# Delta rule's query, key and value projections as three fp32r products, with the weights split by GpSimd

## What was changed

The three projections of the delta rule become three fp32r products each. GpSimd rounds and subtracts XT once, and then the three weights, chunk by chunk: a rounding of 512 columns and two subtractions of 256 columns. The loads of the first two weights are issued ahead of the loads of the pairs 1 to 3; the third comes in slot 0, and its high parts use slot 1. The 8 columns move to a tile of their own, z to slot 3, and the gates' slots change places. Some semaphores of earlier stages are merged into shared ones.

```diff
+        MIX_X = (halves(13348, KC, S), halves(15396, KC, S))
+        MIX_FOURS = [view(XT2R[:].rearrange("p a b -> p (a b)"), 4, 512), view(XSR[:].rearrange("p a b -> p (a b)"), 4, 512)]
+        MIX_ARENA = [halves(9252, 4, 512), halves(11300, 4, 512)]
+        MIX_SLOT = [view(SLOTR[1][:, 2048 * q:2048 * q + 2048], 4, 512) for q in range(2)]
+        MIX_WEIGHTS = [(3, MIX_FOURS), (2, MIX_ARENA), (0, MIX_SLOT)]
...
             keep_keys([2, 3])
             T.add(used[3])
+            sp.wait_ge(sem("kept"), T.due(sem("kept")))
+            def mixer_weights(s_, c0):
+                fill(s_, (slot(s_, KC, 512), rows(w_in, c0, c0 + 512)))
+
+            mixer_weights(3, 1536)
+            mixer_weights(2, 2048)
             with T.loop("sb", 3) as i:
                 qk(dyn(w_in, i * P + P), dyn(w_in, i * P + (SBW + P)))
 
-            sp.wait_ge(sem("kept"), T.due(sem("kept")))
-            for n_, s_ in enumerate((3, 2, 3)):
-                fill(s_, (slot(s_, KC, 512), rows(w_in, 1536 + 512 * n_, 2048 + 512 * n_)))
-            fill(2, (slot(2, KC, 512), rows(w_in, 3072, 3584)))
-            sp.wait_ge(used[0], T.due(used[0]))
-            fill(0, (slot(0, KC, 8), rows(w_in, 3584, 3592)))
+            sp.wait_ge(used[1], T.due(used[1]))
+            T.add(used[1])
+            mixer_weights(0, 2560)
+            mixer_weights(3, 3072)
+            sp.dma_start(WF[:, :, 0:8], rows(w_in, 3584, 3592)).then_inc(sem("wf_here"), 16)
...
-            for n_, s_ in enumerate((3, 2, 3, 2)):
-                fill(s_, (slot(s_, KC, 512), rows(w_in, 3592 + 512 * n_, 4104 + 512 * n_)))
+            for n_, s_ in enumerate((2, 3, 2, 3)):
+                mixer_weights(s_, 3592 + 512 * n_)
...
-            def channels(s_, g, b):
+            def mixer_weight(n_):
+
+                s_, high = MIX_WEIGHTS[n_]
+                T.add(here[s_], 16)
+                pe.wait_ge(sem("mix_split"), T.next(sem("mix_split")))
+                return lambda h, k: (high[k // 4][:, k % 4, :], low_of(s_, KC, 512)[:, k, :])[h]
+
+            def channels(w, g, b):
 
                 take(b)
                 for c in range(2):
-                    m = group(ps[:, b, c * S:(c + 1) * S], ((slot(s_, KC, 512)[:, k, (2 * g + c) * P:(2 * g + c + 1) * P], XT[:, k, :])
-                                                             for k in range(KC)))
+                    own = slice((2 * g + c) * P, (2 * g + c + 1) * P)
+                    m = group(ps[:, b, c * S:(c + 1) * S], sum((thirds(lambda h: w(h, k)[:, own], lambda h: MIX_X[h][:, k, :]) for k in range(KC)), []))
                 m.then_inc(full["a"][b], 1)
                 T.add(free["a"][b])
...
             sb_scores(3)
-            pe.wait_ge(here[3], T.next(here[3], 16))
-            channels(3, 0, 0)
+            w = mixer_weight(0)
+            channels(w, 0, 0)
             sb_sums()
             sb_turn()
-            channels(3, 1, 7)
+            channels(w, 1, 7)
             release(3)
...
+            pool.wait_ge(sem("mix_turned"), 1)
+            pool.tensor_copy(MIX_X[0], XT[:]).then_inc(sem("pool_high"), 1)
+            pool.wait_ge(sem("pool_high"), T.next(sem("pool_high")))
+            for k in (0, KC // 2):
+                ks = slice(k, k + KC // 2)
+                pool.tensor_tensor(MIX_X[1][:, ks, :], XT[:, ks, :], MIX_X[0][:, ks, :].bitcast(F32), ALU.subtract)
+            for s, n in ((0, ARRIVED[0]), (2, ARRIVED[2]), (3, ARRIVED[3])):
+                T.add(here[s], n - T.due(here[s]))
+            for s, high in MIX_WEIGHTS:
+                pool.wait_ge(here[s], T.next(here[s], 16))
+                for k in range(KC):
+                    raw, low = (view(x[s][:], KC, 512)[:, k, :] for x in (SLOT, SLOTR))
+                    own = high[k // 4][:, k % 4, :]
+                    pool.tensor_copy(own, raw).then_inc(sem("pool_high"), 1)
+                    pool.wait_ge(sem("pool_high"), T.next(sem("pool_high")))
+                    for half in (slice(0, 256), slice(256, 512)):
+                        m = pool.tensor_tensor(low[:, half], raw[:, half], own[:, half].bitcast(F32), ALU.subtract)
+                m.then_inc(sem("mix_split"), 1)
...
             norm("mix", squared=False)
+            signal("mix_turned")
             for t in range(NT):
```

More of the change, by code:

```diff
@@ L153, in twin @@
             return x, nc.alloc_sbuf_tensor_at(name + "_R", shape, F32R, offset=at)
-        ARH = nc.alloc_sbuf_tensor_at("ARH", [P, 17408], F32R, offset=arena_at)
+        ARH = nc.alloc_sbuf_tensor_at("ARH", [P, 17444], F32R, offset=arena_at)
         ps = ctx.enter_context(nc.psum_tensor("ps", [P, 8, 512], F32))
@@ L159, in program @@
         H = sb("H", [P, NT, D])
-        XS = sb("XS", [P, NT, D])
+        XS, XSR = twin("XS", [P, NT, D])
         XT, XTR = twin("XT", [P, KC, S])
@@ L274, in program @@
         DOT, AV = arena(4080, NT, TOPK), arena(4112, NT, TOPK)
+        ARRIVED = {0: 224, 2: 80, 3: 96}
         DIAG = arena(5600, RING, P)
@@ L293, in program @@
         POSI = sb("POSI", [P, S], I32)
+        FOX_GCOL, FOX_LOGF, FOX_CUMT = 1, 2, 3
+        MLA_ANGLE, MLA_KROPE, MLA_KVA = 1, 2, 3
         full = {r: [sem(f"full_{r}{b}") for b in range(8)] for r in "va"}
@@ L461, in _ @@
             pair(1)
-            sp.wait_ge(sem("cumt_ready"), 1)
+            sp.wait_ge(sem("fox_gates"), FOX_CUMT)
             sp.wait_ge(sem("pads_ready"), 1)
@@ L863, in summed @@
             def summed():
-                pe.wait_ge(sem("logf_ready"), T.next(sem("logf_ready")))
+                pe.wait_ge(sem("fox_gates"), FOX_LOGF)
                 pe.wait_ge(sem("const_here"), T.next(sem("const_here"), 32))
@@ L1028, in _ @@
             mla_proj(grown=True)
-            pe.wait_ge(sem("krope_ready"), T.next(sem("krope_ready")))
+            pe.wait_ge(sem("mla_keys"), MLA_KROPE)
             evacuated(4, 5, 6, 7)
@@ L1148, in _ @@
             sb_turn()
-            for n_, s_ in ((1, 2), (2, 3)):
-                pe.wait_ge(here[s_], T.next(here[s_], 16))
+            for n_, freed in ((1, (2,)), (2, (0, 1))):
+                w = mixer_weight(n_)
                 for g in range(2):
-                    channels(s_, g, 2 * n_ + g)
-                release(s_)
-            pe.wait_ge(here[0], T.next(here[0], 16))
+                    channels(w, g, 2 * n_ + g)
+                for s_ in freed:
+                    release(s_)
+            pe.wait_ge(sem("wf_here"), T.next(sem("wf_here"), 16))
             take(0)
             for t in range(NT):
-                m = group(ps[:, 0, 8 * t:8 * t + 8], ((cols(XT, t, k), slot(0, KC, 8)[:, k, :]) for k in range(KC)))
+                m = group(ps[:, 0, 8 * t:8 * t + 8], ((cols(XT, t, k), WF[:, k, 0:8]) for k in range(KC)))
+                first(m)
             m.then_inc(full["v"][0], 1)
             T.add(free["v"][0])
-            release(0)
-            row_tile(2, (6, 7), XT, reader="a")
+            row_tile(3, (6, 7), XT, reader="a")
             def gate_part(n_, b, ks=range(KC)):
                 c, t = n_ // 2, n_ % 2
-                s_ = 3 - c % 2
+                s_ = 2 + c % 2
                 if ks[0] == 0:
@@ L1692, in _ @@
             act.copy(WFH, WF[:]).then_inc(sem("norm_high"), 1)
-            act.wait_ge(sem("gcol_ready"), 1)
+            act.wait_ge(sem("fox_gates"), FOX_GCOL)
             high_norm(XHL[0], "attn0")
@@ L1744, in _ @@
                 m.then_inc(free["a"][g], 1)
-            act.wait_ge(sem("angle_ready"), T.next(sem("angle_ready")))
+            act.wait_ge(sem("mla_keys"), MLA_ANGLE)
             act.activation(COS, ANG[:, 0, :], ACT.Sin)
@@ L1754, in _ @@
             root()
-            act.wait_ge(sem("kva_used"), T.next(sem("kva_used")))
+            act.wait_ge(sem("mla_keys"), MLA_KVA)
             for t in range(NT):
@@ L2331, in _ @@
             settled(7)
-            signal("gcol_ready")
+            signal("fox_gates")
             def low_quarters(s):
@@ L2364, in _ @@
             dve.wait_ge(chain, T.next(chain))
-            signal("logf_ready")
+            signal("fox_gates")
             low_pair(0)
@@ L2378, in _ @@
             settled(5)
-            signal("cumt_ready")
+            signal("fox_gates")
             value(1, 1)
@@ L2442, in _ @@
                 dve.wait_ge(chain, T.next(chain))
-            signal("angle_ready")
+            signal("mla_keys")
             dve.wait_ge(sem("sin_ready"), T.next(sem("sin_ready")))
@@ L2466, in _ @@
             dve.wait_ge(chain, T.next(chain))
-            signal("krope_ready")
+            signal("mla_keys")
             gained(CKT, "ckv", 2)
-            signal("kva_used")
+            signal("mla_keys")
             dve.wait_ge(sem("kva_ready"), T.next(sem("kva_ready")))
```

## What the kernel has to compute

```python
def token_mixer(xn, w_in, gdn_conv, ...):
    proj = xn @ w_in
    (sb_q, sb_k, sb_v, g_q, g_k, g_v, g_z, g_b, g_a, gate_sb, gate_gdn) = jnp.split(proj, offs, axis=-1)
    o_sb = stick_breaking_attention(heads_sb(sb_q), heads_sb(sb_k), heads_sb(sb_v))
    qkv = jax.nn.silu(causal_dwconv(jnp.concatenate([g_q, g_k, g_v], axis=-1), gdn_conv))
    cq, ck, cv = jnp.split(qkv, 3, axis=-1)       # cq, ck: l2norm by head
    beta = jax.nn.sigmoid(g_b)
    g = -jnp.exp(gdn_a_log) * jax.nn.softplus(g_a + gdn_dt_bias)
    o_g = gated_delta_rule(cq, ck, cv, beta, g)
    o_g = rmsnorm_2(o_g, gdn_norm_g) * jax.nn.silu(g_z)
    merged = jax.nn.sigmoid(gate_sb) * (o_sb @ w_sb_up) + jax.nn.sigmoid(gate_gdn) * (o_g @ w_gdn_up)
    return merged @ w_mix_out
```

## Baseline

| what | value |
|---|---|
| median of 3 runs | 1782.11 us (1780.32 to 1783.01) |
| profiled execution, its time | 1781.02 us |
| its span | 1779.2 us |
| TensorE matmul busy | 1623.0 us (91%) |
| VectorE busy | 1089.0 us (61%) |
| ScalarE busy | 565.2 us (32%) |
| GpSimd busy | 393.2 us (22%) |
| chain that ended last | PE 69%, DMA 17%, DVE 7%, issue 2%, POOL 2%, ACT 1% |

### Profiler output for the unedited kernel

The page is one execution under the profiler, slowest core; times in us unless marked ns, Lnnn a source line. Parts: engine busy times, 40 slices in busy tenths (PEclk is TensorE's granted clock), DMA queues, the critical chain, the costliest instruction groups (busy, mean ns, idle before and its releaser), DMA issues.

```text
span 1779.2 us, 22218 instructions
## 1 busy us (share of the span) xinstructions
PE 1623.0 (91%) x7739; PEld 1147.0 (64%) x7739; DVE 1089.0 (61%) x2471; ACT 565.2 (32%) x1123; POOL 393.2 (22%) x313
## 2 busy tenths in 40 slices
PE   7999999999999999999999999898778888888877
PEld 5888999968789999786575595534333344434332
DVE  7557655555476555354645444877777677767765
ACT  2454444335434443333320132222222222222212
POOL 3363100001021000000000001453333444353540
PEclk9999999999999999999999999999999899999989
DMA  6635765515556663333403633999999999999996
GB/s 214 214 96 148 231 202 175 166 62 178 174 171 201 189 198 109 84 130 135 167 32 121 232 108 109 420 420 420 420 421 421 421 422 420 422 421 422 421 421 286
DMA packets 209566, 445.87 MB, mean 251 GB/s; under 512 B 10816, under 2 KB 141280, under 8 KB 174816
## 3 DMA queue, kind: packets, MB, share of 16 engines
q0 software_dynamic: 36864, 268.45, 36.3%
q1 hardware_dynamic: 172640, 176.59, 30.8%
HBM read 440.78 MB, written 4.19 MB: 250 GB/s over the span
## 4 chain that ended last, share of the span: by engine, by line
PE 69%; DMA 17%; DVE 7%; issue 2%; POOL 2%; ACT 1%; SPq 0%; DVEq 0%; ACTq 0%
PE ps L604 32%; DMA OT<-in_peer_uv,IX 13%; PE ps L1525 13%; PE ps L824 7%; PE ps L1318 3%; PE ps L1187 3%; PE ps L1174 3%; PE ps L773 2%; DMA SLOT<-in_peer_uv,IX 2%; DMA SLOT<-in_fox_w_in 2%; PE ps L610 1%; DVE SLOT L2981 1%; POOL SLOT_R L2069 1%; PE ps L682 1%; DVE SLOT_R L2256 1%
## 5 line engine op out<-in xcount | busy, mean ns | idle before, releaser
L1525 PE MATMUL ps<-SLOT,AR 128*128 128x512 f32 x512 | 264.4, 672 | 93.3 <-ACT AR L1993 93.3
L2116 POOL DMA_INDIRECT SLOT<-in_peer_uv,IX x128 | 134.4, 1050 | 774.4 <-DVE IX L2961 540.3
L604 PE MATMUL ps<-ARH 128*128 128x256 f32 (+1 forms) x2120 | 275.8, 285 | 0.0
L604 PEld LDWEIGHTS ps<-ARH 128*128 128x128 f32 x2120 | 265.1, 192 | 3.5 <-issue 0.2
L1525 PEld LDWEIGHTS ps<-SLOT,AR 128*128 128x128 f32 x512 | 108.3, 216 | 243.3 <-issue 129.3
L2981 DVE SCALAR_TENSOR_TENSOR SLOT<-SLOT,V 128x1024 f32<-128x1024 f32 x128 | 153.3, 1224 | 75.4 <-DMA SLOT<-in_peer_uv,IX 73.6
L2256 DVE TENSOR_TENSOR ARH<-SLOT,ARH 128x2048 fp32r<-128x2048 f32 (+1 forms) x88 | 168.2, 1916 | 47.3 <-ACT ARH L1616 31.2
L1525 PE MATMUL ps<-AR 128*128 128x512 f32 x320 | 144.0, 599 | 8.2 <-ACT AR L1993 8.2
L1987 ACT ACTIVATE AR<-AR 128x4 f32<-128x4 f32 (+1 forms) x66 | 13.5, 205 | 377.0 <-DVE SLOT L2981 191.2
L824 PE MATMUL ps<-ARH 128*128 128x512 f32 x528 | 124.5, 391 | 1.9 <-DVE ARH L2256 1.0
L1525 PEld LDWEIGHTS ps<-AR 128*128 128x128 f32 x320 | 60.0, 191 | 80.9 <-issue 64.3
(11 more groups left out here) (448 smaller groups left out, 2696.7 us busy)
## 6 DMA issues: line engine op xcount, KB each, us to landing
SLOT<-in_w_gate SPq DMA_DIRECT2D x44, 512.0 KB, 4.0
SLOT<-in_w_up SPq DMA_DIRECT2D x44, 512.0 KB, 5.3
SLOT<-in_w_down SPq DMA_DIRECT2D x44, 512.0 KB, 5.2
SLOT<-in_w_in SPq DMA_DIRECT2D x9, 2048.0 KB, 8.0
SLOT<-in_fox_w_in SPq DMA_DIRECT2D x20, 512.0 KB, 5.6
XT<-in_w_pq_by_head SPq DMA_DIRECT2D x7, 1024.0 KB, 9.1
SLOT<-in_w_uq_by_pair SPq DMA_DIRECT2D x8, 768.0 KB, 4.6
SLOT<-in_fox_w_o SPq DMA_DIRECT2D x4, 1024.0 KB, 8.5
```

What stands on the lines that cost most here:

```text
L604: m = pe.matmul(outp, l, r, start=(n_ == 0), stop=(n_ == len(pairs) - 1))
L1525: m = pe.matmul(ps[:, b, :], DIAG[:, j, :], v_row(j)[:, c * 512:(c + 1) * 512], start=False, stop=closing)
L2116: pool.indirect_dma_start(PAIR[j], None, pairs, bass.IndirectOffsetOnAxis(IX[:, t, j:j + 1], 0)).then_inc(gathered[j], 16)
```

## Timing with the edit

New time over old: 1.0024, so close to no change.

The changed kernel is slower: 1785.81 us median (1781.22 to 1789.00, 13 runs) beside 1780.91 us for the kernel before (1778.62 to 1784.82, 13 runs). The ratio is 1.0024, interval 1.0016 to 1.0032, so 2.8 to 5.7 us. Its profiled execution took 1783.53 us, span 1781.7 us.

What follows compares the result with a forecast made beforehand. TensorE was taken to set the pace from the last pair of heads to the end of the z projection. A saving of 6.1 us less about 4 of costs gave 1780.0 us, range 1775.5 to 1785.0.

Steps and rivals of the forecast that it cites:

- The saving: Two remaining weights' products from 27.79 to 23.0 us, second half of the first weight's from 7.07 to 5.75: together 6.1 us.
- The third weight: Starts when slot 0 is free, about 764 us; split at about 795, TensorE wants it near 797: 0 to 3 us waiting.
- a convolution that starves GpSimd: Slow case: third weight split only near 810 us, 13 us of waiting less 6 saved, plus pairs' losses: about 1790 us.
- VectorE's stretch: In the attention's pairs: VectorE's operations on two SBUF operands stretch beside GpSimd, some 2 us over the pairs.
- The row given for that price: VectorE's subtraction of 2048 columns, cited as taking 3.02 instead of 2.17 us.
- The loads: Early 2 MB loads stand ahead of pair 1's small ones: 1 to 2 us.
- The prediction's own three costs: Waiting for the third weight 0 to 3 us, VectorE's stretch some 2, early loads 1 to 2; netted as about 4.

## Review

### Why the prediction was wrong

The prediction said 1780.0 us, a small gain; the kernel takes 1785.81 us, 0.24% (0.16 to 0.32%) over the kernel before. The step that failed is the price of what GpSimd's splitting does to VectorE: the prediction put it at some 2 us over the four pairs of heads of the attention, and it cost 6.4 us. The main cause of the loss is this splitting beside the pairs: it stretches VectorE's operations on two SBUF operands from 0.55 to between 0.80 and 0.92 us on average, VectorE is late with what TensorE's sums wait for, and the pairs take 64.66 us instead of 56.51. With the splitting of the weights left out (the parts of XT stood in for the weights' parts) the same kernel took 1777.56 us, 0.9973 of the kernel before, and VectorE's operations were back at 0.55 us.

Point by point:

- **The saving was right.** The prediction counted 4.8 us behind the pairs and 1.3 us in the last pair. At full clock the products behind the pairs, with the 8 columns and z, took 44.93 us in fp32 and 40.03 us as fp32r products: 4.9 us. In the last pair, without GpSimd's work, 19.32 us became 18.11: 1.2 us.
- **The third weight was not late.** It was expected to be ready at 795 us, just in time. GpSimd ended it at 795.1 us, and TensorE came to it at 806 us, as the pairs had slipped; that it wasn't late is partly owed to this. GpSimd needed 17.6 to 20.0 us a weight, not 24. The way to a slow result that the prediction named, a convolution that starves GpSimd, did not happen.
- **VectorE's stretch was mis-sized.** Its 2 us are what one pair lost: the six operations that follow one another ahead of the sums took 5.43, 5.38 and 5.76 us in the three pairs beside which GpSimd split a weight, and 3.15 in the pair where it did not, most of them going from 0.55 to between 0.85 and 1.08 us. Over the four pairs the splitting cost 6.4 us (64.66 us with it, 58.28 without): nearly nothing in pair 0, where the late load held TensorE up as long, 2.2 in pair 1 and 4.0 in pair 3. In pair 3 only 2.6 of the 4.0 are VectorE's; a granted clock of 0.72 from 782 to 788 us, behind the late sums, goes with the rest.
- **The row given for that price was read wrongly.** The prediction set VectorE's subtraction of 2048 columns at 2.17 us alone and 3.02 beside GpSimd. But 2.17 is a mean over three lengths; alone it took 2.28 us. And the same trace has one of 4.33 us (the timeline of the kernel before: the undisturbed one, then the one of 4.33 us behind its GpSimd subtraction, then the rounding that ran when the one of 3.02 us began):

```profile
37.99 2.28 DVE L2256 TENSOR_TENSOR SLOT_R<-SLOT,ARH 128x2048 fp32r<-128x2048 f32 x1
...
69.37 2.39 POOL L2069 TENSOR_TENSOR SLOT_R<-SLOT,ARH 128x1024 fp32r<-128x1024 f32 x1
69.58 4.33 DVE L2256 TENSOR_TENSOR SLOT_R<-SLOT,ARH 128x2048 fp32r<-128x2048 f32 x1
...
90.85 1.05 POOL L2067 CAST ARH<-SLOT 128x1024 fp32r<-128x1024 f32 x1
```

  The operation of 4.33 us lost 2.05 us, nearly the 2.18 that GpSimd's subtraction still had to run; the one of 3.02, which began at 91.02, lost 0.74, nearly the 0.88 that the rounding still had to run. Two operations of one length thus lost very different times, each nearly what was left of GpSimd's instruction, so a factor from one row is no price for another. This is read from two rows; no experiment varied it.
- **The loads cost more than the 1 to 2 us put down.** With the splitting left out, moving the second weight's load behind the next pair's took the pairs from 58.28 to 55.29 us: 3.0 us. Of these 1.5 are the wait for the load; the other half is TensorE's projection behind it, which took 8.6 instead of 7.2 us at a granted clock of 0.65. With the splitting in place the same move left the pairs as slow as they were (65.26 against 64.66 us): pair 0 got its 2.7 us back, but GpSimd's second weight then ran beside pair 1, and the granted clock was lower behind the waits (0.77 from 750 to 765 us, 0.50 from 782 to 786). The whole kernel took 1784.22 us with this move, which its interval doesn't tell from the changed kernel.

The prediction's own three costs (0 to 3 us of waiting, some 2, 1 to 2) come to about 5 us in their middles, and it took 4 off; that is a small part of the miss.

The terms add up in the order in which they were taken out: 6.4 for the splitting, then 3.0 for the load, less 1.2 saved in the last pair, make the pairs' 8.2 us. In the other order the load counts nothing (-0.6) and the splitting 10.0, so the two costs overlap, and 6.4 is not VectorE's alone. The products behind the pairs give 4.9 back at equal clock. That is 3.3 us net, and the timed runs say 2.8 to 5.7. The changed kernel's own trace shows only 1.65 us over the kernel before, since the first profile of the kernel before lost 3.4 us to a lower clock behind the pairs and the changed kernel's 1.7; against a second profile of the kernel before it is 3.3. Whether the last microsecond of the median lies behind the mixer stays open.

The Trainium skill has the rule: "SBUF — State Buffer", section "Who interferes with whom", says that a VectorE instruction with two SBUF inputs contends with a GpSimd instruction that reads SBUF, and that one with at most one SBUF input, outside the two-port modes, does not. The traces agree on both: beside GpSimd's work the operations that read two SBUF tiles (`AR<-AR,CT`) went from 0.55 to 0.97 us and more, and those that read one and a PSUM bank (`AR<-AR,ps`) stayed at 0.55. With GpSimd's subtractions left out, its roundings alone, which read one operand, gave 0.85 to 0.96 us, in line with a rule that asks only that GpSimd reads SBUF.

### What to carry to other kernels

Before work is given to an idle GpSimd, look at what VectorE does in that stretch. Here the operations with two SBUF operands, on a path that TensorE waited for, took up to 1.9 times as long, while those with a PSUM operand did not change. Price this by counting: how many such operations follow one another in the chain (six, which together lost 2.2 to 2.6 us), and how often the chain comes round beside GpSimd's work (three pairs). The price of one long operation did not give it.

The 6 us that the fp32r products save on TensorE came through whole (0.9961 of the kernel before) only where neither the split nor an early load ran beside the pairs, in a run that leaves the weights out. A split made elsewhere wasn't tried.

### What the runs showed of the hardware

A wait of TensorE was paid more than once. Behind the 1.5 us wait for the load in the changed kernel the granted clock was 0.62 from 732.7 to 737.0 us, and the projection took 1.5 us longer; in the run with roundings only the same wait of 1.5 us was followed by a clock of 1.00 and a projection of 7.16 us. So the second payment doesn't come in every execution. The windows of the changed kernel (length, then PE, PEld, DVE, ACT and POOL busy, granted clock, DMA share, GB/s) show the lower clock there, behind the late sums of the last pair, and behind the 8 columns; the last row is the run with roundings only:

```profile
732.70:737.00 4.30, 4.23 (x12) 3.52 (x13) 1.81 (x4) 2.99 (x5) 4.14 (x7) 0.62 0.25 64
782.00:788.00 6.00, 4.28 (x25) 4.09 (x25) 3.48 (x7) 1.31 (x3) 5.76 (x8) 0.72 0.01 3
820.00:826.00 6.00, 6.00 (x20) 3.22 (x20) 3.50 (x10) 3.81 (x2) 0.00 (x0) 0.72 0.00 0
...
732.90:737.00 4.10, 4.07 (x19) 3.63 (x20) 1.61 (x4) 3.14 (x5) 3.79 (x6) 1.00 0.20 51
```
